# Which expert weights come from a bf16 copy, when they are loaded, and f32 expert loads in two halves

## What was changed

`PRE` goes from 20 experts (2 to 10, then most of the even numbers, 29 and 31) to 19: 0 to 9, then 11, 13, 15, 18, 20, 22, 25, 27 and 29. So the first ten passes all take the bf16 copy through SP's queue. The f32 loads go from 12, two of them ahead of the routing's last part, to 13, all in the passes. One more copy is made in the attention, two fewer during and after the second gate, none after its 21st unit. The loads for passes 0 and 1 move behind the last routing step. An f32 load in a pass is issued as two halves of 3072 columns: the first where the load was, the second after that pass's `scatter`.

```diff
-NPC = 20
+NPC = 19
...
-        PRE = [s for s in range(2, NE) if s not in (11, 13, 15, 17, 19, 21, 23, 25, 27, 30)]
+        PRE = list(range(10)) + [11, 13, 15, 18, 20, 22, 25, 27, 29]
...
-            if i in (1, 5, 8, 12, 15, 19, 22):
+            if i in (1, 4, 7, 10, 13, 16, 19, 22):
                 precast(1)
...
-        def wload(p, xr=()):
+        def wload(p, xr=(), half=(0, 1)):
...
             else:
-                gdma(wx[b], wmoe_d[r0:r0 + 128, :], [], [wx[b]], ("wx", b))
+                for h in half:
+                    gdma(wx[b][:, h * 3072:(h + 1) * 3072], wmoe_d[r0:r0 + 128, h * 3072:(h + 1) * 3072], [], [wx[b][:, h * 3072:(h + 1) * 3072]], (("wx", b), ("m2", b) if b < 8 else ("ws", b - 8))[h])
...
-            if i in (12, 16, 20, 24, 27, 30):
+            if i in (9, 12, 15, 18, 21):
                 precast(1)
...
-        wload(0)
-        wload(1)
-        precast(1)
         wo_mm(12)
...
-        for p_ in range(2, 5):
+        for p_ in range(0, 5):
             wload(p_)
...
+        later = []
         st_T(0); st_up(0)
         for s in range(NS):
...
             gather(s + 3)
             for j in range(NB, NS):
                 if (j - NB) * 30 // (NS - 1 - NB) == s:
-                    wload(j, [("pass", s)])
+                    two = SEQ[j] < NE and SEQ[j] not in PRE
+                    wload(j, [("pass", s)], (0,) if two else (0, 1))
+                    if two:
+                        later.append(j)
             if s + 1 < NS:
                 st_up(s + 1)
             scatter(s)
+            for j in later:
+                wload(j, (), (1,))
+            later.clear()
```

## What the kernel has to compute

```python
# per core: x (2048, 1024), ctx (256, 1024); one layer
h  = modulate(rmsnorm(x, norm1_g), sh1, sc1)
x  = x + g1 * token_mixer_latent(h, k_ctx, v_ctx, ...)   # conv branch, windowed attention, gates, w_o
h  = modulate(rmsnorm(x, norm2_g), sh2, sc2)
# top-1 group of 4, top-2 of its 8 experts: two of 32 experts per token, weights `combine`
for e in range(32):
    a, u = split(h @ w_up[e], 2)                         # w_up[e] (1024, 512)
    y = y + combine[:, e:e+1] * ((silu(a) * u) @ w_down[e])   # w_down[e] (256, 1024)
x  = x + g2 * y
return rmsnorm(x, final_g)
```

## Where the time went without the edit

| what | value |
|---|---|
| median of three runs | 1096.2 us |
| the profiled execution, time | 1102.43 us |
| its span (core 2, the slowest) | 1100.9 us |
| spans of the 8 cores | 1067.4 to 1100.9 us |
| TensorE matmul busy | 713.9 us (65%) |
| VectorE busy | 543.3 us (49%) |
| ScalarE busy | 399.5 us (36%) |
| GpSimd (Pool) busy | 332.4 us (30%) |
| bf16 copies to DRAM on Pool's queue | 20 of 1536 KB, median 46.9 us to landing |
| bf16 weight loads on SP's queue | 20 of 1536 KB, median 34.3 us to landing |
| f32 weight loads on Pool's queue | 12 of 1536 KB landed, median 32.7 us to landing |

### Its profile

The page is one execution under the profiler, slowest core; times in us unless marked ns, Lnnn a source line. Parts: engine busy times, 40 slices in busy tenths (PEclk is TensorE's granted clock), DMA queues, the critical chain, the costliest instruction groups (busy, mean ns, idle before and its releaser), DMA issues. The chain is left out here.

```text
span 1100.9 us, 15933 instructions; the slowest of 8 cores (1067.4 to 1100.9 us)
## 1 busy us (share of the span) xinstructions
PE 713.9 (65%) x4967; PEld 424.0 (39%) x5048; DVE 543.3 (49%) x1047; ACT 399.5 (36%) x719; POOL 332.4 (30%) x309
## 2 busy tenths in 40 slices
PE   0149999989889897997972005347776556776400
PEld 0146444445445443443431004235554434555300
DVE  0165866548778785344545302224553345454443
ACT  0483233236456531857763002112222112222162
POOL 2020000034345420000334205065544465655300
PEclk9969999999899998999986557768888788889855
DMA  9999999999999649995599996989877899999688
GB/s 136 318 221 160 114 141 135 135 132 126 112 108 130 73 96 219 172 216 198 93 163 174 156 182 190 250 158 184 164 159 164 192 193 203 197 202 229 104 255 359
DMA packets 70715, 190.25 MB, mean 173 GB/s; under 512 B 15192, under 2 KB 15576, under 8 KB 65760
## 3 DMA queue, kind: packets, MB, share of 16 engines
q0 software_dynamic: 38256, 103.82, 65.2%
q1 hardware_dynamic: 32096, 85.26, 25.2%
q10 hardware_dynamic: 272, 0.07, 0.0%
HBM read 238.74 MB, written 88.64 MB: 297 GB/s over the span
## 5 line engine op out<-in xcount | busy, mean ns | idle before, releaser
L326 PE MATMUL ps<-s_B 128*128 128x512 bf16 (+3 forms) x3664 | 624.7, 331 | 43.2 <-DVE s_B L288 14.9
L326 PEld LDWEIGHTS ps<-s_B 128*128 128x128 bf16 (+1 forms) x3744 | 341.0, 100 | 313.0 <-issue 102.9
L319 ACT ACTIVATE s_B<-ps 128x512 bf16<-128x512 f32 (+4 forms) x350 | 182.7, 576 | 324.1 <-PE ps L326 294.8
L334 PE MATMUL ps<-s_identb,s_B 128*128 128x128 bf16 x816 | 73.5, 261 | 219.2 <-DMA s_B<-h_rows,s_slst 169.0
L334 PEld LDWEIGHTS ps<-s_identb,s_B 128*128 128x128 bf16 x816 | 65.2, 119 | 229.2 <-issue 226.8
L319 ACT ACTIVATE s_B<-ps,s_B,s_A 128x256 bf16<-128x256 bf16 (+1 forms) x156 | 78.6, 584 | 194.5 <-PE ps L334 190.6
L297 DVE SCALAR_TENSOR_TENSOR s_B<-ps,s_slst,s_B 128x512 f32<-128x512 f32 x128 | 88.0, 744 | 120.2 <-DMA acc_rows<-s_B,s_slst 105.5
L288 DVE TENSOR_TENSOR s_B<-ps,s_B 128x512 f32<-128x512 f32 (+2 forms) x156 | 101.6, 670 | 82.7 <-PE ps L326 62.3
L1069 POOL DMA_INDIRECT acc_rows<-s_B,s_slst x64 | 102.5, 1602 | 116.1 <-DVE s_B L297 88.5
L294 DVE TENSOR_SCALAR s_B<-ps,s_A,s_B 128x256 bf16<-128x256 bf16 (+1 forms) x156 | 55.4, 417 | 95.3 <-PE ps L334 93.9
L1054 POOL DMA_INDIRECT s_B<-h_rows,s_slst x64 | 67.0, 1048 | 91.8 <-DMA s_slst<-slot_list 45.8
(11 more groups left out here) (75 smaller groups left out, 241.9 us busy)
## 6 DMA issues: line engine op xcount, KB each, us to landing
w_cast<-wmoe POOLq DMA_DIRECT2D x20, 1536.0 KB, 46.9
s_B<-w_cast SPq DMA_DIRECT2D x20, 1536.0 KB, 34.3
s_B<-wmoe POOLq DMA_DIRECT2D x12, 1536.0 KB, 32.7
s_B<-x SPq DMA_DIRECT2D x32, 512.0 KB, 20.7
s_B<-wada POOLq DMA_DIRECT2D x12, 1024.0 KB, 31.2
s_B<-win POOLq DMA_DIRECT2D x8, 1024.0 KB, 31.7
acc_rows<-s_B SPq DMA_DIRECT2D x16, 512.0 KB, 16.5
s_B<-acc_rows SPq DMA_DIRECT2D x16, 512.0 KB, 12.6
```

Source lines behind the costliest of these rows:

```text
L319: S.op("act", lambda e: e.activation(out=out, in_=a, func=func, **kw), aps(a, scale, bias), aps(out, accum))
L326: ins = e.matmul(o, lhsT=l, rhs=r, start=s0, stop=s1)
L334: ins = e.transpose(o, i_, identb[:])
```

## On the chip

New time over old: 0.984, so faster.

The changed kernel took 1081.0 us against 1097.0 us, a ratio of 0.984 (95% interval 0.980 to 0.988): 1.6% faster, where 1071 us and 25 us were forecast. A later comparison on a chip where the kernel before took 1089.5 us gave 0.985 (0.980 to 0.991), so different comparisons are set side by side here by their ratios. A time is the median of all executions of a kernel, among them some that ran slower at a lower granted clock; the ratios leave those out, and differences in time are taken from the ratios.

The account below looks back on a forecast made before the run. The prediction held that Pool's queue delayed the lists before the first pass and gathers and stores in the passes. Its terms, -36 + 26 - 13 - 2 = -25 us, gave 1071 us, between 1048 and 1094.

Parts of the forecast that it names:

- three transfers: Between router and first gather: two f32 loads and one copy leave Pool's queue, so the list load starts about 36 us earlier.
- The rival idea: Passes, from a follow-up's forecast: the later weights' waits halve the gain; time about 1098 us, ratio 1.00; no chance given.
- the gate's own transfers: Second gate, before the list stores: its transfers were counted as some 2 us saved.
- 8.6 us for each f32 load: Passes: 85.6 us of TensorE's waits laid on ten f32 loads; three more loads cost 26 us.
- the halves: Passes: a store waits behind 5.4 us instead of 10.9; about 1 us back per load, 13 us in all.
- ways to the other side: Passes: halves bring nothing, last f32 load 10.9 us late; about 1097 us, with more contention 1108; slower had chance 0.08.
- an f32 load's transfer time: Passes: 10.9 us on Pool's queue against 5.1 on SP's; by this alone three more loads cost 17 us.

## Afterwards

### Why the forecast of 25 us faster came out at 16

**The main cause: Pool's queue ahead of the lists.** Each expert list is written by small indirect stores on Pool's queue, and before the change these stood behind f32 loads and copies of 1.5 MB each. The changed kernel's first gather starts 10.1 us after the last list store, the earlier one's 45.8 (mean of the cores). With the old queue put back into the changed kernel (the first two experts' weights as f32 loads, and the copies issued where they had been), the gap was 41.6 us, and the ratio to the kernel before went from 0.985 to 1.011 on the same chip. So clearing the queue is worth about 28 us, and all the rest of the change costs: that kernel stood 1.1% (0.7 to 1.5%) above the one before.

**The size was right, the list of what fills the queue was not.** The prediction named three transfers, two f32 loads and one copy issued at about 581 us, and gave them the whole 36 us. It had that size from the wait itself, and so it came out although the list was short. With these three alone put back the gap was 25.2 us: they are 15 us. Three copies issued at 535 us make up most of the rest: with them the gap is 41.6 us, and Pool's queue is 60.9% busy from 524 to 580 us where it was 0.7% without. By 580 us it had moved 3.6 MB, and the three copies are 4.7. The timeline of the kernel before showed when transfers were issued at 580 us, not how far the queue had got with what stood before them. The gap itself is known to a few us: a kernel with the same code as before up to the first gather had 39.3 us where the kernel before had 45.8.

**The gain goes through, whatever comes behind.** With three transfers put back the 15 us appear almost whole in the time (16 us), and the passes took 367.8 us, as in other runs with 13 split loads (366.7 to 372.0). The rival idea, that an earlier start would be given back as a wait for the weights of later passes, does not hold.

**The term with the wrong sign: the gate's own transfers.** The prediction counted -2 us for them; it was the other way. The first list store is issued 4.9 us later than before (527.8 against 522.9 us, mean of the cores). Pool does not wait between the places where the copies of the second gate stand in the program: five of them now go out together at 399 us, three before, and one more in the attention. In the four traces with five copies there the first store comes at 525.5 to 527.8 us, in the three with two or three copies at 522.9 to 523.8, so that the delay is about 4 us. The traces also show what the copies hold up. Core 2 from 500 to 520 us, after the change and then before; the last three numbers are the granted clock, the busy share of the 16 DMA engines and GB/s:

```profile
500.00:520.00 20.00, 12.25 (x75) 5.67 (x73) 6.63 (x21) 13.61 (x18) 0.00 (x0) 0.83 1.03 167
```

```profile
500.00:520.00 20.00, 14.00 (x102) 6.83 (x103) 8.57 (x28) 14.11 (x19) 0.00 (x0) 1.00 0.50 189
```

A wait of ACT (ScalarE) from 400 to 530 us on core 2 after the change, which the trace before does not have:

```profile
ACT s_B L319 <- DMA h_rows<-s_B: 5.3, 2, 3.2
```

With five copies at 399 us the DMA engines are still full from 500 to 520 us (1.00 to 1.02 on the mean of the cores, against 0.24 to 0.35 with two or three), ACT waits 2.3 to 5.3 us for stores of `h_rows` to land, against none, and PE (TensorE) waits 8.1 to 10.5 us for ACT, against 6.6. The granted clock from 398 us to the first list store is a little lower too (0.940 to 0.952 against 0.953 to 0.961), and how much of the delay goes with it is not shown.

On the mean of the cores the change gave 19.8 us where 25 were forecast: the last list store is issued 4.6 us later instead of 2 us earlier, the passes cost 10.1 instead of 13, and the end 1.1 more. The measured times go by the slowest core and by several executions and give 16 us; what makes the other 4 us was not taken apart.

**The passes: right in sum by luck, from two sizes that were both too large.** The prediction took 8.6 us for each f32 load from PE's waits, so 26 us for three more, and gave back 13 us for the halves: +13. Measured, the stretch from first gather to last scatter grew by 10.1 us. But with three of the 13 loads taken away, it shrank by only 10 us (368.8, the mean of four profiles, to 358.8): about 3.3 us each. Of these 10 us some 3 are a wait for the very last f32 load, which the prediction had among its ways to the other side: in the last pass PE waits for it 3.8 us (mean of the cores, 10.9 were feared), and 0.6 for all weights where that pass takes a copy. Between two kernels that both have the old queue ahead of the lists, ten split loads took 351.1 us and 13 took 368.8: 5.9 us each, about the 5.8 us by which the prediction put an f32 load's transfer time above that of a bf16 load. So three more loads cost 10 to 18 us, not 26. PE's waits in the passes were not all the f32 loads' doing: with three loads fewer PE still waits 84.7 us for gathered rows, against 86.1 to 93.7 with 13 (mean of the cores). Dividing the waits by the loads made each too dear.

**The halves: about 1 us per load beside ten loads, less clear beside 13.** On the kernel before, with ten f32 loads, they took 10.8 us off the passes and 0.8% off the time (ratio 0.992, 0.989 to 0.995): the predicted 1 us per load. With 13 loads, issuing both halves together lengthened the passes by 3.4 us (368.8 to 372.2) and raised the ratio from 0.984 and 0.985 to 0.991, some 7 us. The times alone therefore do not show that the halves are worth less there; the waits do. The halves still cut VectorE's wait for stores from 113.7 to 60.1 us; PE's wait for gathers stayed at 93 us, where with ten loads it fell from 90.9 to 71.4. And PE's wait for the last f32 load is 3.8 us with its second half behind a scatter, 0.9 with both halves ahead of it. A further reason may lie in the queues. Queues from the first gather to the last scatter on core 2 (packets, MB, share of 16 engines), before the change and then after it:

```profile
q0 software_dynamic: 16714, 42.91, 65.2%
q1 hardware_dynamic: 13328, 26.74, 22.5%
```

```profile
q0 software_dynamic: 19163, 48.02, 72.7%
q1 hardware_dynamic: 10976, 22.02, 18.1%
```

Pool's queue carries 5.1 MB more, in a stretch no shorter, and the engines are 91% busy instead of 88%. A store let past half a load may only move the wait to the gathers behind it. That the fuller queue is the reason is argued from these shares; no run varied it by itself.

**Open.** Two kernels had ten split loads in the passes, at other passes, and took 351.1 and 358.8 us; the place of the loads may matter, but it wasn't tried. One profile of a kernel varies: the same kernel gave 372.0 and 366.7 us in the passes, so what rests on one pair of profiles, the price of a load and of the halves above all, is known to some 5 us.

The Trainium skill, page "DMA: Bandwidth & Descriptors", section "SWDGE vs HWDGE vs iDMA", states that only one queue is allocated for DMAs issued from GpSimd. The traces agree: loads, copies, gathers and stores issued by Pool all appear as q0, and a list store behind copies waits for them (45.8 us against 10.1).

### What to carry to other kernels

A small store whose landing starts a new stage should find its queue empty: count all that is still in the queue by its busy share in the stretch before, not only the transfers issued last. Spreading large transfers over the program paces them only where the issuing engine really waits between their places; without a wait all of them go out at once and hold up the transfers of another stage. Before a wait total is divided among suspected causes, take some of the causes away and see how much of it goes with them.

### What the runs showed of the hardware that was not expected

A backlog in Pool's queue outlives its issue by far. Three copies of 4.7 MB together, issued at 535 us, still cost the lists 16 us at the end of the routing, 80 us later (25.2 us to the first gather without them, 41.6 with them): by 580 us, when the next three transfers were issued, the queue had moved 3.6 MB.
